# A decoder trunk's 31-tap conv: one of its two channel groups moved from VectorE to GpSimd

## The chip, the cores and the metric

The kernel runs on one core of one Trainium2 chip. That core has TensorE (PE in the profile, matmuls and transposes), VectorE (DVE), ScalarE (ACT), GpSimd (POOL, which also issues the indirect gathers) and SyncE (SP, which issues the other DMAs). The metric is the device time of one execution in microseconds (us), lower is better.

## What is computed

Two layers over 256 tokens of 1024 features: a mixer (attention branches, a conv branch, a pooling branch), a cross-attention into 256 memory tokens, and an expert layer in which each token picks 128 of 16,384 single-neuron experts and needs one row of `u` and one of `v` for each. The conv branch is the one that changes:

```python
def _conformer_conv(a, b, conv_w, conv_b, ln_g, ln_b, pw_w, pw_b):
    h = a * jax.nn.sigmoid(b)
    h = jnp.pad(h, ((0, 0), (CONV_WIDTH - 1, 0), (0, 0)))      # CONV_WIDTH = 31
    h = lax.conv_general_dilated(h, conv_w[:, None, :], window_strides=(1,), padding='VALID', ...,
                                 feature_group_count=D_CONV) + conv_b      # D_CONV = 256, depthwise
    h = jax.nn.silu(_layernorm(h, ln_g, ln_b))
    return h @ pw_w + pw_b
...
# _peer, for each token: act = gelu(h . u[ic]); out = sum over experts of (gate * act) * v[ic]
```

## The kernel before

The work is cut into token tiles of 128 and runs in five stages, one after the other with a barrier between. A stage does the dense work (mixer, cross-attention, routing to experts) of one tile of one layer, and at the same time the expert work of the tile before. The first stage has dense work only; the second to fourth have both (the second also projects the memory of layer 2); the last has expert work only.

**Experts.** A stage with experts serves 128 "rows": row k is, for each of the 128 tokens, its k-th expert, 128 descriptors of 8 KB (`u` and `v` together), 1 MB in all. GpSimd gathers a row into one of 10 slots of `uv_rows` (`gather`, L503) and then writes gate times identity into that slot's `diag` (`spread_gate`, L497). VectorE takes the dot product with `u` (L548), ScalarE applies gelu (L1021) and scales `diag` (L1028), TensorE multiplies `diag` with `v` and accumulates in `acc_pe` (L1300). When TensorE has finished row k, the semaphore `slots_free` lets GpSimd gather row k + 10. Rows go in batches of two.

**Dense work.** Each engine runs the steps of a written list (`FIRST_PLAN`, `MEM_PLAN` for the second stage, `PLAN` for the third and fourth, `LAST_PLAN`). Between steps stand batches of expert rows; `spread` hands out how many, in proportion to the numbers in `LENGTH`, and TensorE gets them one batch later than VectorE. TensorE results go through four PSUM banks. SyncE streams 2 MB weight blocks (`blocks`) into two places.

**The conv.** `conv_in` (VectorE, L657 and L660) makes `hc`, channels on the partitions: two groups g of 128 channels, each with 30 old and 128 new tokens. Steps `conv0` to `conv7` run `conv_taps` (L671, L674): 31 taps, for each both groups in turn, 62 instructions of 128x128 f32 a stage. An instruction waits for the one before the last (`settle(1)`), which wrote the same group. After `conv7` VectorE raises `conv_out`; TensorE's step `conv_norm` waits for it and transposes both groups of `conv` into the bank of job "CT". VectorE's `conv_norm` (L808 to L813) takes mean and variance from that bank.

GpSimd has no dense work. In the first stage it waits for the first expert indices (`first_routed`) and then gathers 10 rows; in the others it alternates `gather` and `spread_gate`, waiting for `slots_free` each time.

Of the kernel before, what the change touches and what calls it, by code (L numbers as in the profile page):

```python
# [11 lines left out]
ALU = mybir.AluOpType  # L12
# [3 lines left out]
P = 128  # L16
# [11 lines left out]
CONV_W = 31  # L28
# [38 lines left out]
for _name, _w in (("causal", S), ("cadd", NC), ("cvalid", NC), ("cur", 4 * P), ("prev", 4 * NC), ("flag", 1)):  # L67
# [36 lines left out]
BANKS = 4  # L104

SPARE_SLOT = 4
FIRST_PLACES = [2, 3, 4, 0, 1] * 3 + [2, 0, 3, 4, 1]
# [47 lines left out]

LENGTH = {"mix_norm": 4, "ab": 4, "zq": 4, "zk1": 4, "zk2": 4, "conv_in": 0, "conv": 2, "rope": 3, "branch_gates": 0,
          "sel_exps": 0, "win_exps": 0, "sel_values": 4, "win_values": 4, "turn_kv": 5, "rank": 3, "rank_more": 2, "rank_pairs": 3, "rank_pairs_more": 3, "look_up": 3, "look_up_more": 3,
# [30 lines left out]
for _bits in (10, 20):  # L188
# [11 lines left out]
    "x_mixed", "x_attended", "norm_var", "norm_rstd", "xs_max", "xs_probs", "experts_ranked", "mem_gained",  # L200
    "rope_reduced", "zeroed", "routed",

# [11 lines left out]
def build_program(nc, a):  # L214
    with ExitStack() as ctx:
        def sb(name, shape, dt=F32):
            return ctx.enter_context(nc.sbuf_tensor(name, shape, dt))
# [30 lines left out]
        ident = sb("ident", [P, P])  # L248
        zero = sb("zero", [P, P])
        roots = sb("roots", [P, 3])  # L250
# [62 lines left out]
        def stage(dense, experts, mem_layer=None, first=False, last=False):  # L313
# [52 lines left out]
            def wait_drained(eng, job):  # L366

                eng.wait_ge(drained[at[job] % BANKS], at[job] // BANKS + 1)
# [53 lines left out]
            with nc.Block(no_gpsimd_drain=not last) as block:  # L422
# [71 lines left out]
                def _(pool):  # L494
# [6 lines left out]
                    def gather(k, earlier=served):  # L501
# [4 lines left out]
                                landed[slot_of(k, earlier)], 16)  # L506

                    if first:

                        pool.wait_ge(sems["first_routed"], 1)  # L510
                        pool.wait_ge(sems["mem_g_kept"], 16)
# [10 lines left out]
                    else:  # L522

                        for k in range(ROWS, PAIRS):
                            if k % (PAIRS // 4) == 0:
                                pool.wait_ge(sems["gates_ready"], k // (PAIRS // 4))
                            pool.wait_ge(sems["slots_free"], k - ROWS + 1)
                            gather(k)
                            spread_gate(k)
                    if not first and not last:  # L530

# [8 lines left out]
                def _(dve):  # L540
                    v = nc.vector
# [110 lines left out]
                    def conv_in():  # L652
# [10 lines left out]
                        drain(ins, "AB")  # L663
                        wait_drained(dve, "AB")

                    def conv_taps(lo, hi):
                        for k in range(lo, hi):
                            for g in range(2):
                                step.settle(1)
                                if k == 0:  # L670
                                    ins = v.tensor_scalar(conv[:, g, :], hc[:, g, 0:P], small("cw", g * CONV_W, 1),  # L671
                                                          small("cb", g, 1), ALU.mult, ALU.add)
                                else:
                                    ins = v.scalar_tensor_tensor(out=conv[:, g, :], in0=hc[:, g, k:k + P],  # L674
                                                                 scalar=small("cw", g * CONV_W + k, 1),
                                                                 in1=conv[:, g, :], op0=ALU.mult, op1=ALU.add)
                                step.mark(ins)
                        step.settle()
                        if hi == CONV_W:
                            dve.sem_inc(sems["conv_out"], 1)  # L680

# [608 lines left out]
                def _(pe):  # L1290
# [246 lines left out]
                    def conv_norm():  # L1537
                        pe.wait_ge(sems["conv_out"], 1)
                        turn("CT", [conv[:, g, :] for g in range(2)])

# [231 lines left out]
```

## Time and profile before

| | us |
|---|---|
| median of 3 runs | 1773.12 (1773.02 to 1773.52) |
| the profiled execution | 1783.3 |
| its span in the trace | 1781.5 |

| engine | busy us | share of the span |
|---|---|---|
| TensorE | 1351.1 | 76% |
| VectorE | 1099.9 | 62% |
| GpSimd | 665.8 | 37% |
| ScalarE | 515.7 | 29% |

Of the 697 MB that the DMA moves, 537 MB are the 512 gathered rows. The profile cuts the span into 40 slices of 44.5 us. In the first five the DMA moves 394, 275, 172, 155 and 235 GB/s; from the sixth on 377 to 423, in most slices 420. Busy time tells little here by itself: what counts is whether the engine of a stretch holds up the gathers, and whether the gathers already fill the DMA.

### The profile page before, as it was taken

The numbers are of one execution on the slowest core, as the hardware profiler recorded it, in microseconds if no ns is written. First come the engines' busy times: TensorE is split into PE (matmuls) and PEld (weight loads), VectorE is DVE, ScalarE is ACT, GpSimd is POOL, SyncE is SP. The second block draws the span as 40 slices with busy tenths as digits, with TensorE's granted clock in tenths as the row PEclk, the third lists the DMA queues.
The fourth block names the chain that finished last, engine by engine and source line by source line (L and its number), as shares of the span: only waits on it lengthen the run. The fifth ranks groups of instructions, "written<-read, shape, count | busy, mean of one in ns | idle before, by whom it ended". The sixth has DMA issues, their size and how long they took to land. (4 is left out here: it accounts for less than half of the span.)

```text
span 1781.5 us, 22728 instructions
## 1 busy us (share of the span) xinstructions
PE 1351.1 (76%) x8310; PEld 690.7 (39%) x8310; DVE 1099.9 (62%) x2760; ACT 515.7 (29%) x1295; POOL 665.8 (37%) x1028
## 2 busy tenths in 40 slices
PE   8999976679999857676888677767888766555565
PEld 4856842234564533222354343223354431111111
DVE  5510488985343748798444758798544768954444
ACT  3421232253312222225232222225332223221112
POOL 0000224434334334445333444344433445555541
PEclk9999987779999979878889889787989986787768
DMA  9643599999999999999999999999999999999996
GB/s 394 275 172 155 235 384 423 384 377 421 423 423 414 422 420 423 421 421 421 422 422 418 422 413 420 422 393 421 422 422 420 422 419 421 419 420 421 422 421 249
DMA packets 87232, 696.57 MB, mean 391 GB/s; under 512 B 10064, under 2 KB 10192, under 8 KB 11728
## 3 DMA queue, kind: packets, MB, share of 16 engines
q0 software_dynamic: 73728, 536.90, 72.7%
q1 hardware_dynamic: 13392, 158.21, 21.6%
q8 instruction: 66, 1.08, 0.2%
q14 instruction: 46, 0.38, 0.1%
HBM read 692.97 MB, written 2.10 MB: 390 GB/s over the span
## 5 line engine op out<-in xcount | busy, mean ns | idle before, releaser
L503 POOL DMA_INDIRECT uv_rows<-uv_in,idx x512 | 506.4, 989 | 1073.2 <-PE acc_pe L1300 828.9
L1300 PE MATMUL acc_pe<-uv_rows,diag 64*64 64x512 f32 x4096 | 620.9, 735 | 328.0 <-ACT diag L1028 311.5
L548 DVE CUSTOM_DVE_ANT_0 uv_rows<-uv_rows,h_ps 128x1024 f32<-128x1024 f32 x512 | 608.4, 1218 | 246.8 <-DMA uv_rows<-uv_in,idx 235.0
L1300 PEld LDWEIGHTS acc_pe<-uv_rows,diag 64*64 64x64 f32 x4096 | 155.4, 155 | 701.9 <-ACT diag L1028 482.0
L1021 ACT ACTIVATE gelu_b<-act_b,h_scale 128x2 f32<-128x2 f32 x255 | 75.1, 295 | 761.5 <-DVE act_b L548 741.8
L1327 PEld LDWEIGHTS bank<-h_t,w_ring 128*128 128x128 f32 x1472 | 167.8, 193 | 22.5 <-issue 20.3
L1327 PE MATMUL bank<-h_t,w_ring 128*128 128x128 f32 x1472 | 172.9, 278 | 3.0 <-issue 1.9
L1327 PE MATMUL bank<-w_ring,h_t 128*128 128x512 f32 x352 | 159.6, 607 | 5.5 <-ACTq L1069 5.5
L497 POOL TENSOR_TENSOR diag<-ident_st,gate 128x64 f32<-128x64 f32 x512 | 159.1, 311 | 10.0 <-DVE gate L937 0.5
L1028 ACT ACTIVATE diag<-diag,gelu_b 128x64 f32<-128x64 f32 x510 | 149.6, 340 | 8.3
L1066 ACT ACTIVATE area<-bank 128x512 f32<-128x512 f32 (+2 forms) x77 | 43.2, 561 | 240.8 <-PE bank L1327 166.5
L820 DVE TENSOR_TENSOR xs<-xs,bank 128x512 f32<-128x512 f32 x16 | 11.0, 687 | 157.9 <-PE bank L1327 157.9
L1327 PEld LDWEIGHTS bank<-w_ring,h_t 128*128 128x128 f32 x352 | 66.5, 194 | 98.2 <-issue 90.8
L674 DVE SCALAR_TENSOR_TENSOR conv<-hc,smalls,conv 128x128 f32<-128x128 f32 x240 | 68.7, 356 | 0.4
L1322 PE MATMUL bank<-ident,area 128*128 128x128 f32 x216 | 38.0, 331 | 31.4 <-ACT area L1041 20.4
L1021 ACT ACT_TABLE_LOAD x40 | 51.3, 1283 | 1.8
L1322 PEld LDWEIGHTS bank<-ident,area 128*128 128x128 f32 x216 | 30.9, 172 | 51.5 <-issue 22.6
L580 DVE TENSOR_TENSOR h_t<-bank,smalls 128x512 f32<-128x512 f32 x24 | 15.8, 688 | 43.8 <-PE bank L1322 32.9
L548 DVE DVE_READ_ACCUMULATOR2_ANT act_b<- 128x1 f32 x512 | 42.2, 82 | 0.0
L856 DVE MAX8 half_v<-area 128x8 f32<-128x128 f32 x128 | 28.0, 280 | 21.4 <-ACTq L1069 21.2
L1327 PEld LDWEIGHTS bank<-h_t,uv_rows 128*128 128x128 f32 x320 | 36.2, 192 | 1.0 <-issue 1.0
L1327 PE MATMUL bank<-h_t,uv_rows 128*128 128x128 f32 x320 | 36.4, 275 | 0.0
(213 smaller groups left out, 1203.6 us busy)
## 6 DMA issues: line engine op xcount, KB each, us to landing
w_ring<-blocks_in SPq DMA_DIRECT2D x57, 2048.0 KB
uv_rows<-blocks_in SPq DMA_DIRECT2D x11, 2048.0 KB, 14.3
uv_rows<-uv_in,idx POOLq DMA_INDIRECT x512
w_ring<-blocks_in SPq DMA_DIRECT2D x3, 1024.0 KB
zq_kept<-blocks_in SPq DMA_DIRECT2D x2, 1024.0 KB, 8.2
tcon<-tile_consts_in SPq DMA_DIRECT2D x4, 432.5 KB, 12.3
xs<-x_in SPq DMA_DIRECT2D x2, 512.0 KB, 17.0
uv_rows<-blocks_in SPq DMA_DIRECT2D x1, 1024.0 KB, 9.3
```

The costliest lines, as they stand in the source:

```text
L497: nc.gpsimd.tensor_tensor(diag[:, slot_of(k, earlier), :], ident_st[:, :], gate[:, k:k + 1].to_broadcast([P, HT]), ALU.mult).then_inc(sems ...
L503: nc.gpsimd.indirect_dma_start(uv_rows[:, slot_of(k, earlier), :, :].rearrange("p a n -> p (a n)"), None, a["uv"], bass.IndirectOffsetOnAx ...
L548: v.tensor_tensor_reduce(u_row, u_row, h_ps[:, :], 1.0, 0.0, ALU.mult, ALU.add, act_b[:, k // B % AHEAD, k % B:k % B + 1]).then_inc(sems[" ...
L580: ins = v.tensor_tensor(h_t[:, 4 * i:4 * i + 4, :], bank_of(job)[:, :].rearrange("p (c t) -> p c t", c=4), small(gain, 4 * i, 4).unsqueeze ...
L674: ins = v.scalar_tensor_tensor(out=conv[:, g, :], in0=hc[:, g, k:k + P], scalar=small("cw", g * CONV_W + k, 1), in1=conv[:, g, :], op0=ALU ...
L856: step.mark(v.max(top[:, g, lo], values(g)))
L1021: s.activation(gelu_b[:, b % AHEAD, :], act_b[:, b % AHEAD, :], ACT.Gelu_apprx_tanh, scale=h_scale[:, 0:1]).then_inc(sems["gelu_done"], 1)
L1028: s.activation(diag[:, slot_of(k), :], diag[:, slot_of(k), :], ACT.Copy, scale=gelu_b[:, b % AHEAD, k % B:k % B + 1]).then_inc(sems["diag_ ...
L1066: drain(s.activation(out, src, func, **kw), job)
L1300: mm = pe.matmul(acc_pe[c * HT:(c + 1) * HT, r * BLK:(r + 1) * BLK], diag[tok, slot_of(k), :], uv_rows[tok, slot_of(k), 1, c * BLK:(c + 1) ...
L1322: mm = pe.transpose(out[:, i * P:(i + 1) * P], src, ident[:, :])
L1327: mm = pe.matmul(out, lhs, rhs, start=(i == 0), stop=(i == len(pairs) - 1))
```

## The change

- The taps of group 1 go to GpSimd (`conv_tap`): for each tap a multiply into a new buffer `tap` and an add into `conv[:, 1, :]`, both 128x128 f32, each waiting for the one before by the new semaphore `pool_taps`. GpSimd's first tap waits for `conv_in_ready`, which VectorE raises behind `conv_in`.
- In the first stage all 31 taps stand ahead of the first gather. In stages two to four tap k stands behind gather 26 + k and its `spread_gate`. In the last stage nothing changes.
- VectorE keeps the 31 taps of group 0. In stages two to four even taps go into `conv[:, 0, :]` and odd ones into `conv_u[:, 0, :]`, with `settle(1)`, and one more instruction adds the two. In the first stage there is one sum and each tap waits for the one before (`settle(0)`).
- TensorE's `conv_norm` also waits for `pool_taps` to reach 62.
- `LENGTH["conv"]` goes from 2 to 1, so `spread` hands out the rows anew: of 321 units the dense steps now have 313. `zero` shrinks from 128 columns to 8.

```diff
-LENGTH = {... "conv_in": 0, "conv": 2, ...
+LENGTH = {... "conv_in": 0, "conv": 1, ...
...
+                    def conv_tap(k):
+                        out, w = conv[:, 1, :], small("cw", CONV_W + k, 1).to_broadcast([P, P])
+                        if k == 0:
+                            pool.wait_ge(sems["conv_in_ready"], 1)
+                            nc.gpsimd.tensor_tensor(out, hc[:, 1, 0:P], w, ALU.mult).then_inc(sems["pool_taps"], 1)
+                            pool.wait_ge(sems["pool_taps"], 1)
+                            nc.gpsimd.tensor_tensor(out, out, small("cb", 1, 1).to_broadcast([P, P]),
+                                                    ALU.add).then_inc(sems["pool_taps"], 1)
+                            pool.wait_ge(sems["pool_taps"], 2)
+                            return
+                        nc.gpsimd.tensor_tensor(tap[:, :], hc[:, 1, k:k + P], w, ALU.mult).then_inc(
+                            sems["pool_taps"], 1)
+                        pool.wait_ge(sems["pool_taps"], 2 * k + 1)
+                        nc.gpsimd.tensor_tensor(out, out, tap[:, :], ALU.add).then_inc(sems["pool_taps"], 1)
+                        pool.wait_ge(sems["pool_taps"], 2 * k + 2)
                     if first:
+                        for k in range(CONV_W):
+                            conv_tap(k)
                         pool.wait_ge(sems["first_routed"], 1)
...
                             gather(k)
                             spread_gate(k)
+                            if not last and TAPS_FROM <= k < TAPS_FROM + CONV_W:     # TAPS_FROM = 26
+                                conv_tap(k - TAPS_FROM)
...
                     def conv_taps(lo, hi):
+                        sums = [conv[:, 0, :], conv[:, 0, :] if first else conv_u[:, 0, :]]
                         for k in range(lo, hi):
+                            out, w = sums[k % 2], small("cw", k, 1)
+                            step.settle(0 if first else 1)
...
                         if hi == CONV_W:
+                            if not first:
+                                step(v.tensor_tensor(sums[0], sums[0], sums[1], ALU.add))
                             dve.sem_inc(sems["conv_out"], 1)
...
                         pe.wait_ge(sems["conv_out"], 1)
+                        pe.wait_ge(sems["pool_taps"], 2 * CONV_W)
                         turn("CT", [conv[:, g, :] for g in range(2)])
```

GpSimd in the first stage, before: the first gathers stand right behind the start.

```order
L1760 MEMSET const-uint8-127 128x1
L493 UNCONDITIONAL_BRANCH [waits barrier_Pool_Activation_PE_DVE_SP_gather]
L503 DMA uv_rows<-uv_in,idx 128x2048 [waits mem_g_kept,first_routed]
L503 DMA uv_rows<-uv_in,idx 128x2048 x5
L503 DMA uv_rows<-uv_in,idx 128x2048 [waits bank_filled3]
```

And now (L515, L517, L521 and L524 are `conv_tap`, L505 is `gather`):

```order
L495 UNCONDITIONAL_BRANCH [waits barrier_Pool_Activation_PE_DVE_SP_gather]
L515 ISA
L515 TENSOR_TENSOR conv<-hc,smalls 128x128 [waits conv_in_ready]
L517 TENSOR_TENSOR conv<-conv,smalls 128x128 [waits pool_taps]
L521 TENSOR_TENSOR tap<-hc,smalls 128x128 [waits pool_taps]
L524 TENSOR_TENSOR conv<-conv,tap 128x128 [waits pool_taps]
...
L505 DMA uv_rows<-uv_in,idx 128x2048 [waits mem_g_kept,first_routed,pool_taps]
```

62 tap instructions, a chain, stand between the start and the first gather; the pair L521, L524 comes 30 times.

GpSimd in the second stage, from the end of its untouched part on (L505 `gather`, L499 `spread_gate`):

```order
L505 DMA uv_rows<-uv_in,idx 128x2048 [waits slots_free]
L499 TENSOR_TENSOR diag<-ident_st,gate 128x64
L515 TENSOR_TENSOR conv<-hc,smalls 128x128 [waits conv_in_ready]
L517 TENSOR_TENSOR conv<-conv,smalls 128x128 [waits pool_taps]
L505 DMA uv_rows<-uv_in,idx 128x2048 [waits slots_free,pool_taps]
L499 TENSOR_TENSOR diag<-ident_st,gate 128x64
L521 TENSOR_TENSOR tap<-hc,smalls 128x128
L524 TENSOR_TENSOR conv<-conv,tap 128x128 [waits pool_taps]
```

Each of 31 gathers now has two tap instructions ahead of the next gather; before, every gather followed straight on the `spread_gate` of the one before.

TensorE in the second stage around `conv_norm`, before (L1300 is the work on expert rows, L1322 the transposes):

```order
L1300 MATMUL acc_pe<-uv_rows,diag 64x512 x3
L1322 MATMUL bank<-ident,conv 128x128 [waits bank_drained2,conv_out]
L1322 MATMUL bank<-ident,conv 128x128
L1300 MATMUL acc_pe<-uv_rows,diag 64x512 [waits diag_done]
L1300 MATMUL acc_pe<-uv_rows,diag 64x512 x3
...
L1322 MATMUL bank<-ident,area 128x128 [waits bank_drained3,win_exp]
```

And now (L1329 and L1351 are the same two):

```order
L1329 MATMUL acc_pe<-uv_rows,diag 64x512 x3
L1351 MATMUL bank<-ident,conv 128x128 [waits bank_drained2,pool_taps,conv_out]
L1351 MATMUL bank<-ident,conv 128x128
L1351 MATMUL bank<-ident,area 128x128 [waits bank_drained3,win_exp]
L1351 MATMUL bank<-ident,area 128x128 x3
```

The transposes of `conv` stand behind rows 0 to 47 in both, now wait for GpSimd as well, and the 16 transposes of the window attention stand directly behind them, where the two matmul groups of rows 48 and 49 stood.

## Rows read from the trace of the kernel before

**Rows 1.** Busy time by stretch: TensorE, its weight loads, VectorE, ScalarE, GpSimd, clock, DMA share, GB/s.

```profile
0.00:200.00 200.00, 182.70 (x976) 129.01 (x977) 71.29 (x227) 58.40 (x121) 0.20 (x4) 0.98 0.58 233
236.00:260.00 24.00, 22.52 (x135) 12.96 (x135) 22.49 (x74) 7.20 (x17) 8.38 (x14) 1.00 0.94 352
328.00:340.00 12.00, 12.00 (x124) 5.33 (x116) 10.08 (x28) 3.52 (x12) 5.12 (x8) 0.88 0.73 276
372.00:404.00 32.00, 24.84 (x188) 12.91 (x184) 28.38 (x60) 18.57 (x46) 15.37 (x24) 0.89 0.95 358
1168.00:1184.00 16.00, 15.13 (x131) 6.15 (x131) 15.21 (x40) 3.75 (x13) 6.28 (x10) 0.70 0.91 342
1600.00:1740.00 140.00, 81.92 (x452) 18.53 (x448) 68.79 (x113) 24.70 (x84) 71.70 (x112) 0.73 1.01 421
```

**Rows 2.** Timeline of GpSimd: start, us, instruction, idle before it and what ended it.

```profile
200.75 1.11 POOL L503 DMA_INDIRECT uv_rows<-uv_in,idx  x1 [200.31 <-DVE idx L928]
```

**Rows 3.** Timeline of TensorE, first stage, at `conv_norm`.

```profile
74.53 0.38 PE L1322 MATMUL bank<-ident,conv 128*128 128x128 f32 x2
...
78.14 1.88 PE L1327 MATMUL bank<-kv_t,q_t 64*128 64x128 f32 x16 [1.76 <-DVE area L813]
```

**Rows 4.** Timeline of VectorE, first stage.

```profile
29.80 0.60 DVE L671 TENSOR_SCALAR conv<-hc,smalls 128x128 f32<-128x128 f32 x2
30.32 7.81 DVE L674 SCALAR_TENSOR_TENSOR conv<-hc,smalls,conv 128x128 f32<-128x128 f32 x28
38.16 4.50 DVE L643 TENSOR_TENSOR uv_rows<-uv_rows,fixed 128x2048 f32<-128x2048 f32 x2
...
51.14 5.34 DVE L715 TENSOR_TENSOR area<-kv_t,smalls 64x128 f32<-64x128 f32 x16 [6.07 <-ACTq L1069]
...
64.99 0.69 DVE L739 SCALAR_TENSOR_TENSOR area<-bank,tcon 128x512 f32<-128x512 f32 x1 [3.51 <-PE bank L1327]
```

**Rows 5.** The page's costliest groups: the taps (busy us, mean ns, idle before).

```profile
L674 DVE SCALAR_TENSOR_TENSOR conv<-hc,smalls,conv 128x128 f32<-128x128 f32 x240 | 68.7, 356 | 0.4
```

**Rows 6.** Timelines: a VectorE instruction, the ten GpSimd ones that it releases, and GpSimd alternating.

```profile
215.17 0.19 DVE L937 TENSOR_TENSOR gate<-gate,st 128x32 f32<-128x32 f32 x1
215.45 2.55 POOL L497 TENSOR_TENSOR diag<-ident_st,gate 128x64 f32<-128x64 f32 x10 [0.53 <-DVE gate L937]
...
1575.37 0.30 POOL L497 TENSOR_TENSOR diag<-ident_st,gate 128x64 f32<-128x64 f32 x1
1575.83 0.98 POOL L503 DMA_INDIRECT uv_rows<-uv_in,idx  x1 [0.16 <-issue]
```

**Rows 7.** Timelines of VectorE and GpSimd, second stage: two instructions that overlap.

```profile
255.83 0.69 DVE L920 TENSOR_TENSOR area<-area 128x512 f32<-128x512 f32 x1
256.01 0.66 POOL L497 TENSOR_TENSOR diag<-ident_st,gate 128x64 f32<-128x64 f32 x1
```

**Rows 8.** Timelines, second stage: eight taps beside GpSimd's work, and eight with GpSimd idle.

```profile
335.41 2.52 DVE L674 SCALAR_TENSOR_TENSOR conv<-hc,smalls,conv 128x128 f32<-128x128 f32 x8
336.33 0.30 POOL L497 TENSOR_TENSOR diag<-ident_st,gate 128x64 f32<-128x64 f32 x1
...
345.31 2.19 DVE L674 SCALAR_TENSOR_TENSOR conv<-hc,smalls,conv 128x128 f32<-128x128 f32 x8
```

**Rows 9.** Timelines of GpSimd, TensorE and VectorE, second stage, at `conv_norm`.

```profile
389.55 0.97 POOL L503 DMA_INDIRECT uv_rows<-uv_in,idx  x1 [4.88 <-PE acc_pe L1300]
390.54 0.31 POOL L497 TENSOR_TENSOR diag<-ident_st,gate 128x64 f32<-128x64 f32 x1
390.90 0.69 PE L1322 MATMUL bank<-ident,conv 128*128 128x128 f32 x2
...
392.66 1.99 PE L1300 MATMUL acc_pe<-uv_rows,diag 64*64 64x512 f32 x8 [1.07 <-ACT diag L1028]
```

**Rows 10.** Timeline of GpSimd, second stage: the longest wait of this stretch.

```profile
333.87 0.98 POOL L503 DMA_INDIRECT uv_rows<-uv_in,idx  x1 [9.19 <-PE acc_pe L1300]
```

**Rows 11.** Busy time by stretch, as rows 1, while gathers 26 to 56 are issued.

```profile
280.00:392.00 112.00, 77.28 (x505) 34.43 (x497) 97.06 (x257) 39.48 (x107) 44.02 (x67) 0.77 0.97 397
715.00:806.00 91.00, 61.51 (x421) 23.85 (x413) 78.38 (x213) 24.83 (x66) 40.62 (x61) 0.80 1.01 422
```

More of the change, by code:

```diff
@@ L104 @@
 BANKS = 4
+TAPS_FROM = 26
 SPARE_SLOT = 4
@@ L153 @@
              "first_out"]
-LENGTH = {"mix_norm": 4, "ab": 4, "zq": 4, "zk1": 4, "zk2": 4, "conv_in": 0, "conv": 2, "rope": 3, "branch_gates": 0,
+LENGTH = {"mix_norm": 4, "ab": 4, "zq": 4, "zk1": 4, "zk2": 4, "conv_in": 0, "conv": 1, "rope": 3, "branch_gates": 0,
           "sel_exps": 0, "win_exps": 0, "sel_values": 4, "win_values": 4, "turn_kv": 5, "rank": 3, "rank_more": 2, "rank_pairs": 3, "rank_pairs_more": 3, "look_up": 3, "look_up_more": 3,
@@ L200 @@
     "x_mixed", "x_attended", "norm_var", "norm_rstd", "xs_max", "xs_probs", "experts_ranked", "mem_gained",
-    "rope_reduced", "zeroed", "routed",
+    "rope_reduced", "zeroed", "routed", "conv_in_ready", "pool_taps",
     "scalar_step", "norm_squares", "norm_std", "x_normed", "z_copied", "gate_exp", "b_exp", "q_turned",
@@ L248, in build_program @@
         ident = sb("ident", [P, P])
-        zero = sb("zero", [P, P])
+        zero = sb("zero", [P, 8])
+        tap = sb("tap", [P, P])
         roots = sb("roots", [P, 3])
@@ L664, in conv_in @@
                         wait_drained(dve, "AB")
+                        dve.sem_inc(sems["conv_in_ready"], 1)
                     def conv_taps(lo, hi):
+                        sums = [conv[:, 0, :], conv[:, 0, :] if first else conv_u[:, 0, :]]
                         for k in range(lo, hi):
[L668 to L677, printed above, removed]
+                            out, w = sums[k % 2], small("cw", k, 1)
+                            step.settle(0 if first else 1)
+                            if k == 0:
+                                ins = v.tensor_scalar(out, hc[:, 0, 0:P], w, small("cb", 0, 1), ALU.mult, ALU.add)
+                            elif k == 1 and not first:
+                                ins = v.tensor_scalar(out, hc[:, 0, k:k + P], w, None, ALU.mult)
+                            else:
+                                ins = v.scalar_tensor_tensor(out=out, in0=hc[:, 0, k:k + P], scalar=w, in1=out,
+                                                             op0=ALU.mult, op1=ALU.add)
+                            step.mark(ins)
                         step.settle()
                         if hi == CONV_W:
+                            if not first:
+                                step(v.tensor_tensor(sums[0], sums[0], sums[1], ALU.add))
                             dve.sem_inc(sems["conv_out"], 1)
```

## The prediction

> **What bounds the kernel now.** I read the stretches first, because the kernel changes its limit once. Up to 200 us no gather has been issued: GpSimd's first one starts at 200.75 and was released by the first indices [rows 2]. In these 200 us the DMA is 58% busy and TensorE 182.7 of 200 us [rows 1]. This first stage is TensorE's chain, and a microsecond that TensorE loses there is lost at the end.
>
> After it the limit is the DMA. In the last stage, with no dense work, it runs at 421 GB/s and a share of 1.01 for 140 us [rows 1]; that is its full rate here. Where VectorE is busiest the rate is often the same: from 715 to 806 us VectorE is busy 78.4 of 91 us and the DMA still moves 422 GB/s [rows 11]. A faster VectorE can give back only what the DMA idles. A stretch of t us at r GB/s has lost t x (1 - r/421): 3.9 us in 236 to 260, 4.1 in 328 to 340, 4.8 in 372 to 404, all in the second stage, and 3.0 in 1168 to 1184 in the fourth [rows 1]. Only the third of these has the conv ahead of it; the second ends as the conv begins, and is the row loop standing still behind other steps (GpSimd waits 9.19 us for TensorE [rows 10]).
>
> **VectorE's side.** The 240 taps took 68.7 us, 0.286 each since they overlap, so 62 are 17.7 us a stage [rows 5]. In stages two to four 31 remain, 8.9, and one add of about 0.35: 8.5 us less a stage. In the first stage each tap waits for the one before. Its mean duration is 0.356 [rows 5]; with some 0.02 between two (estimate) that is 31 x 0.38 = 11.8 instead of 17.3 (62 at the pitch of 7.81/28 = 0.279 [rows 4]): 5.5 us less, and that is worth nothing, since TensorE does not wait for the taps there and VectorE waits 3.51 us for TensorE right behind them [rows 3, 4].
>
> **GpSimd's side: one instruction.** The trace has no 128x128 one, so I bound it by the 128x64 `spread_gate`: 0.30 us if size cost nothing, 0.60 if all of it did. One row splits it: this one began at 256.01 during a two-input VectorE instruction, which ended at 256.52, and ended at 256.67 [rows 7]. So 0.15 us of it is the pass over 64 columns, and 0.15 comes ahead. For 128 columns that is 0.15 + 0.30 = 0.45 us, which I take. To it comes the wait for the one before. `gate` was ready at 215.36 and the released instruction started at 215.45, 0.09 later [rows 6]; a gather behind a wait started 0.16 after the end of the instruction ahead [rows 6]. I take 0.09 because the same kind of instruction follows; 0.16 to 0.30 is the upper end. Period 0.54 us (0.33 to 0.90); a tap is two, 1.08 us.
>
> **First stage.** `hc` is ready at 29.80, and TensorE wants both groups at 74.53 [rows 3, 4]: 44.7 us. GpSimd needs 62 x 0.54 = 33.5. While VectorE runs `mem_gain`, two instructions with two inputs from SBUF, it stands still for 4.5 us [rows 4]; for meeting the shorter ones I add 1.5. The last tap ends at 29.8 + 39.5 = 69.3, 5.2 us early. TensorE does not wait: 0. GpSimd has nothing else to do until 200.75, so nothing is queued behind. In return VectorE's taps are slowed: eight taps beside GpSimd's work took 2.52 us and eight alone 2.19 [rows 8]. With 128 columns and GpSimd always at work, 15 taps cost at most 15 x (0.38 + 0.30) = 10.2 us instead of 8.4 up to `mem_gain`, which starts at most 1.8 us late. I cost that at nothing, since TensorE is still on its own matmuls then; if that cover were gone it would be the 1.8 us.
>
> The same two rows bear on a rule. By the Trainium skill (SBUF — State Buffer, "Who interferes with whom") VectorE instructions with two SBUF inputs and GpSimd ones that read SBUF exclude each other for a whole instruction. The trace agrees for a long VectorE instruction [rows 7], and not for short ones [rows 8]: the GpSimd instruction amid eight taps kept its 0.30 us, and the taps paid 0.33. What the full rule would make of the first stage is the second rival below.
>
> **GpSimd in stages two to four.** A gather and its `spread_gate` come every 1.46 us when slots are free (0.98 + 0.02 + 0.30 + 0.16, [rows 6]). A tap behind them makes it about 2.58 (1.08, with a longer wait ahead of the next gather). In the third stage gathers 26 to 56 take the 91 us of the row, 3.0 each; the 112 us in the second hold 33 (67 instructions, two a gather), 3.4 each [rows 11]. GpSimd goes from 40.6 busy us of 91 to 74: it is not the pacer, but it no longer catches up quickly. After the wait at 333.87 [rows 10] six gathers followed at 1.46; at 2.58 they just match the DMA, which takes 2.49 for 1.05 MB at 421 GB/s. I charge 0.8 us for such bursts (about 5% of 15 us; at least 0, at most 6 x 1.12 = 6.7 if nothing else were in flight). What is queued behind a late tap is the next gather, and ten slots stand against that.
>
> **TensorE's new wait.** In the second stage the last tap stands behind gather 56 and its `spread_gate`, which ended at 390.85. It would end at 391.9; TensorE came to `conv_norm` at 390.90 [rows 9]. TensorE waits 1.0 us, but it stood idle for 1.07 right behind, on ScalarE [rows 9]: free. Its window transposes now come ahead of rows 48 and 49; that delays two slots and is part of the halving below. In stages three and four `conv_norm` stands ten rows later than gather 56 needs, some 25 us, so nothing.
>
> **The sum.** Of the 4.8 us lost in 372 to 404 I let VectorE's 8.5 us win back half, 2.4: the other half is waits of VectorE for TensorE and ScalarE, GpSimd's hold on the port and the moved rows (ends 0 and 4.8). First stage 0, bursts +0.8, stages three and four 0, the smaller `zero` and the new spread of rows 0 (either sign, 1 us). Together -1.6 us. The profiled execution took 1783.3 us and should take 1781.7; the median is 10.2 us below it and moves by as much: 1773.1 - 1.6 = **1771.5 us**. A difference under 0.2%, 3.5 us, cannot be told from no change.
>
> **Rivals.**
> 1. *The last tap is late in the first stage* (slower). TensorE waits on `pool_taps`, and that time is lost whole. It decides from a period of (44.7 - 6.0)/62 = 0.62 us, against 0.54. At 0.45 + 0.30 it is 0.75: the chain takes 52.5 us, a stall of 7.8, and 1771.5 + 7.8 = 1779.3. For it: 62 dependent instructions in a chain that the trace never shows. Against: the 0.09 of rows 6.
> 2. *Every meeting with VectorE costs a whole instruction.* In the first stage GpSimd would stand for 31 taps x 0.35 = 10.9, `mem_gain` 4.5, the 16 instructions at 51.14 5.3, some 22 with the rest: last tap at 85, stall 10.8, total 1782.3. Against it: [rows 8]. (It is the time by the Trainium skill's rule.)
> 3. *VectorE's relief counts in full* (faster): 4.8 in the second stage and, since the new spread puts one more batch behind `cmp_in` ahead of TensorE's next step, up to 3.0 in the fourth [rows 1], nothing lost to bursts: 1765.3 to 1768.3, say 1767. For it: VectorE is busy 28.4 of 32 us there.
> 4. *GpSimd paces the gathers* in stages two to four. From 1.5 us a tap on its period passes 3.0 [rows 11]; 31 x 0.1 to 0.3 in each of three stages would be 9 to 28 us less what the ten slots hide. At 1.08 it does not.
>
> **How the numbers follow.** Forecast 0.50; late tap 0.19; full exclusion 0.04; full relief 0.25; GpSimd as pacer 0.02. Faster by over 0.2%: full relief, 0.25, and 0.01 from the forecast's low end. Slower: 0.19 + 0.04 + 0.02 = 0.25, less 0.02 for a late tap by under 3.5 us, 0.23. The same: 0.51. The range goes from 1766.0 (most of the full relief) to 1779.5 (the late tap at 0.75).
>
> **What would show it.** Right: in the first stage GpSimd's tap instructions at a pitch near 0.54 us, the last one ending by 70, and TensorE's transposes of `conv` at 74.5 with no wait; the first gather at 200.7; VectorE's taps about 8.5 us shorter a stage; the DMA at 421 GB/s as before, and 372 to 404 a little above 358. Wrong: a pitch over 0.62; transposes of `conv` later than 74.6; a first gather later than 201; stretches below 415 GB/s in 715 to 806, where there are none now.

## The result: slower by 0.25%

| | before | after |
|---|---|---|
| median, six runs each | 1773.32 us | 1779.43 us |
| lowest and highest | 1771.76 to 1780.54 | 1776.70 to 1780.32 |
| the profiled execution | 1783.3 (ahead of the prediction), 1772.37 (again, below) | 1780.32 |

The ratio is 1.0025, with a 95% interval of 1.0013 to 1.0037: 2 to 7 us slower. The two medians lie further apart, 6.1 us; the ratio is worked out from all the runs, and before's go from 1771.76 to 1780.54. I had forecast 1.6 us faster.

One thing has to be said about the trace of before. Its execution took 1783.3 us, longer than any of some 100 timed later (1770.59 to 1780.54). So the kernel before was run and profiled once more; that execution took 1772.37 us (span 1770.6), and below it stands for before. Busy time by stretch, columns as in [rows 1], first the kernel after:

```profile
0.00:200.00 200.00, 182.59 (x983) 128.74 (x984) 69.83 (x198) 58.97 (x122) 31.94 (x66) 0.99 0.58 233
236.00:260.00 24.00, 22.51 (x147) 12.80 (x147) 22.60 (x71) 9.36 (x21) 10.38 (x16) 1.00 1.01 422
328.00:340.00 12.00, 9.74 (x86) 6.25 (x84) 9.71 (x26) 4.00 (x11) 10.04 (x19) 0.92 0.96 403
372.00:404.00 32.00, 24.39 (x177) 13.04 (x177) 23.98 (x51) 22.35 (x54) 18.41 (x33) 0.89 0.90 335
...
1600.00:1740.00 140.00, 81.06 (x448) 18.50 (x448) 69.01 (x113) 24.70 (x84) 71.58 (x113) 0.74 1.01 421
```

And two of the same stretches in the second trace of before:

```profile
328.00:340.00 12.00, 8.88 (x76) 4.34 (x72) 11.78 (x37) 3.55 (x9) 6.72 (x11) 0.87 0.99 422
372.00:404.00 32.00, 29.88 (x205) 18.80 (x202) 25.12 (x56) 20.89 (x52) 16.79 (x27) 0.86 0.96 391
```

The first stage and the last are as before. In the second stage, from 372 to 404 us, the DMA moves 335 GB/s, which loses 32 x (1 - 335/421) = 6.5 us, against 2.3 us at 391. The length of a stage (from VectorE's dot product of its row 0 to that of the next stage) tells where all of it went. This table is worked out from the start times in the traces, one execution of each kernel, in us; the kernels are those of the next section:

| kernel | first gather | second stage | third | fourth | last, to the end |
|---|---|---|---|---|---|
| before (e0) | 198.4 | 420.6 | 400.6 | 403.6 | 326.5 |
| before, the first trace (1783.3 us) | 200.8 | 425.3 | 405.4 | 396.4 | 328.8 |
| after | 200.5 | 430.1 | 399.2 | 402.3 | 326.8 |
| after, old LENGTH (e1) | 200.0 | 420.2 | 401.6 | 402.6 | 327.6 |
| before, new LENGTH (e2) | 200.8 | 428.7 | 400.9 | 401.4 | 326.6 |
| after, no late taps (e3) | 200.6 | 425.3 | 400.7 | 399.5 | 329.8 |
| after, old spread in the second stage (e4) | 201.0 | 421.4 | 401.8 | 399.7 | 328.7 |
| before, one batch moved (e5) | 199.6 | 425.2 | 404.7 | 399.8 | 326.7 |
| after, that batch moved back (e6) | 201.7 | 422.0 | 401.9 | 401.2 | 327.4 |

The second stage is 9.5 us longer, and nothing else by more than the executions differ (the first gather comes at 198.4 to 201.7 in all nine). The two rows of before show how far one kernel's stages can lie apart in two executions, 4.7 us in the second; a stage length is a hint, and the verdicts below go by the timed runs. The first question was what of the change acts in the second stage alone.

From 344 to 376 us the DMA moves 400 GB/s in the kernel after and 421 in e0, from 376 to 408 it moves 342 and 391. In the first of these stretches the new waits stand just ahead of VectorE's step `cmp_out`. Timeline of VectorE, second stage (start, us, instruction, idle before it and what ended it), the kernel after. L808 is the end of the step `cmp_probs`, L702 the taps, L816 `cmp_out`, L571 the dot products of rows:

```profile
349.67 0.37 DVE L808 TENSOR_TENSOR p_cmp<-p_cmp,tcon 128x128 f32<-128x128 f32 x1
...
352.52 0.48 DVE L702 SCALAR_TENSOR_TENSOR conv<-hc,smalls,conv 128x128 f32<-128x128 f32 x1
...
358.17 0.69 DVE L816 TENSOR_TENSOR area<-bank,st 128x512 f32<-128x512 f32 x1 [4.73 <-PE bank L1356]
358.90 1.22 DVE L571 CUSTOM_DVE_ANT_0 uv_rows<-uv_rows,h_ps 128x1024 f32<-128x1024 f32 x1
```

TensorE and GpSimd there:

```profile
350.09 0.33 PE L1351 MATMUL bank<-ident,p_cmp 128*128 128x128 f32 x1 [2.87 <-DVE p_cmp L808]
355.99 2.07 PE L1356 MATMUL bank<-cmp_vb,area 128*128 128x512 f32 x2 [5.57 <-ACTq L1098]
357.99 3.69 PE L1329 MATMUL acc_pe<-uv_rows,diag 64*64 64x512 f32 x16
```

```profile
352.93 0.45 POOL L524 TENSOR_TENSOR conv<-conv,tap 128x128 f32<-128x128 f32 x1
360.79 0.97 POOL L505 DMA_INDIRECT uv_rows<-uv_in,idx  x1 [7.40 <-PE acc_pe L1329]
```

And the same three places in the second trace of before (there `cmp_out` is L787, the taps L674, the rows L548 and L1300):

```profile
352.48 1.22 DVE L548 CUSTOM_DVE_ANT_0 uv_rows<-uv_rows,h_ps 128x1024 f32<-128x1024 f32 x1
...
354.77 2.31 DVE L674 SCALAR_TENSOR_TENSOR conv<-hc,smalls,conv 128x128 f32<-128x128 f32 x8
...
357.69 0.69 DVE L787 TENSOR_TENSOR area<-bank,st 128x512 f32<-128x512 f32 x1 [0.17 <-PE bank L1327]
```

```profile
350.80 3.45 PE L1300 MATMUL acc_pe<-uv_rows,diag 64*64 64x512 f32 x16
356.38 1.20 PE L1327 MATMUL bank<-cmp_vb,area 128*128 128x512 f32 x2 [2.13 <-ACTq L1069]
```

Between `cmp_probs` and `cmp_out` ScalarE loads a table and does eight exponentials, 350.40 to 355.74 in the kernel after, and TensorE's values for `cmp_out` wait for it. Before, a batch of two rows stood in this gap on VectorE (352.48) and on TensorE (350.80). After, none does: VectorE is idle for 4.73 us, TensorE for 5.57, no slot comes free, and GpSimd issues no gather from 352.08 to 360.79. The new `LENGTH` moved that batch from behind `conv4` to behind `cmp_out`. So the theory was: **S**, the new spread of rows costs it, in the second stage; the rival **P**: the taps behind the gathers do (slots refilled later, the port, TensorE's new wait).

### The profile page after: what moved, and what is told of

Read it like the earlier page. It is cut to its first block and busy times, and to the rows that moved or that the text cites. A ratio compares the mean times of both kernels' runs of the same rounds, so it can differ in the third digit from the quotient of the medians.

```text
span 1778.5 us, 22955 instructions
## 1 busy us (share of the span) xinstructions
PE 1352.5 (76%) x8310; PEld 690.9 (39%) x8310; DVE 1083.8 (61%) x2639; ACT 520.8 (29%) x1299; POOL 773.6 (43%) x1276
## 3 DMA queue, kind: packets, MB, share of 16 engines
q8 instruction: 66, 1.08, 0.2%
## 5 line engine op out<-in xcount | busy, mean ns | idle before, releaser
L505 POOL DMA_INDIRECT uv_rows<-uv_in,idx x512 | 501.7, 980 | 921.2 <-PE acc_pe L1329 729.1
L1329 PE MATMUL acc_pe<-uv_rows,diag 64*64 64x512 f32 x4096 | 624.4, 739 | 320.3 <-ACT diag L1057 304.1
L571 DVE CUSTOM_DVE_ANT_0 uv_rows<-uv_rows,h_ps 128x1024 f32<-128x1024 f32 x512 | 610.5, 1218 | 288.6 <-DMA uv_rows<-uv_in,idx 277.3
L1329 PEld LDWEIGHTS acc_pe<-uv_rows,diag 64*64 64x64 f32 x4096 | 156.1, 155 | 693.4 <-ACT diag L1057 472.3
L499 POOL TENSOR_TENSOR diag<-ident_st,gate 128x64 f32<-128x64 f32 x512 | 161.0, 315 | 9.6
L1351 PE MATMUL bank<-ident,area 128*128 128x128 f32 x216 | 35.6, 314 | 40.2 <-ACT area L1070 20.6
L524 POOL TENSOR_TENSOR conv<-conv,tap 128x128 f32<-128x128 f32 x120 | 60.2, 502 | 9.4
L521 POOL TENSOR_TENSOR tap<-hc,smalls 128x128 f32<-128x128 f32 x120 | 51.7, 431 | 2.4
L1351 PEld LDWEIGHTS bank<-ident,area 128*128 128x128 f32 x216 | 28.4, 162 | 54.8 <-issue 19.9
L571 DVE DVE_READ_ACCUMULATOR2_ANT act_b<- 128x1 f32 x512 | 42.0, 82 | 0.0
```

Source lines behind the costliest of these rows:

```text
L499: nc.gpsimd.tensor_tensor(diag[:, slot_of(k, earlier), :], ident_st[:, :], gate[:, k:k + 1].to_broadcast([P, HT]), ALU.mult).then_inc(sems ...
L505: nc.gpsimd.indirect_dma_start(uv_rows[:, slot_of(k, earlier), :, :].rearrange("p a n -> p (a n)"), None, a["uv"], bass.IndirectOffsetOnAx ...
L521: nc.gpsimd.tensor_tensor(tap[:, :], hc[:, 1, k:k + P], w, ALU.mult).then_inc(sems["pool_taps"], 1)
L524: nc.gpsimd.tensor_tensor(out, out, tap[:, :], ALU.add).then_inc(sems["pool_taps"], 1)
L571: v.tensor_tensor_reduce(u_row, u_row, h_ps[:, :], 1.0, 0.0, ALU.mult, ALU.add, act_b[:, k // B % AHEAD, k % B:k % B + 1]).then_inc(sems[" ...
L1329: mm = pe.matmul(acc_pe[c * HT:(c + 1) * HT, r * BLK:(r + 1) * BLK], diag[tok, slot_of(k), :], uv_rows[tok, slot_of(k), 1, c * BLK:(c + 1) ...
```

## The experiments

Each ratio is to the kernel before on the same chip, with its 95% interval; a thousandth is 1.8 us.

**e0: the kernel before, unchanged.**

> The kernel before, unchanged, once more. Its first profiled execution took 1783.3 us where the timed ones took 1773, so its trace may hold some 10 us that the usual execution does not have. Every theory expects a ratio of 1.000 and times of 1772 to 1774 us. If a trace of a usual execution is caught, the first stage should be shorter than in the first trace, where TensorE's matmuls came 0.7 us apart at 209 to 212 us.

1775.3 us, ratio 1.0003 [0.9993, 1.0013]. A difference of one thousandth is the limit of what these runs tell.

**e1: the change, with the old LENGTH.**

```diff
-LENGTH = {... "conv": 1, ...
+LENGTH = {... "conv": 2, ...
```

> The changed kernel with LENGTH of conv back at 2: the rows stand between the steps as before, the taps stay where the change put them. Theory P (the taps behind the gathers cost the time): as slow as the changed kernel, ratio 1.0025, some 1778 us. Theory S (the new spread of the rows costs it): ratio 1.000, 1773 us.

1775.68 us, 1.0010 [1.0001, 1.0020]; second stage 420.2 us. Nearer to S than to P, but the interval leaves room for up to two thousandths of the taps' own.

**e2: the kernel before, with the new LENGTH alone.**

```diff
-LENGTH = {... "conv": 2, ...
+LENGTH = {... "conv": 1, ...
```

> The kernel before with LENGTH of conv at 1 and nothing else. Theory P: ratio 1.000, 1773 us. Theory S: 1.0025, some 1778 us.

1779.04 us, 1.0024 [1.0014, 1.0034]; second stage 428.7. One number in a table, with every instruction of the conv left where it was, makes the kernel as slow as the whole change does (1.0025).

**e3: the change, without GpSimd's taps in the second to fourth stages.**

```diff
-                            if not last and TAPS_FROM <= k < TAPS_FROM + CONV_W:
+                            if False:
...
-                        pe.wait_ge(sems["pool_taps"], 2 * CONV_W)
+                        if first:
+                            pe.wait_ge(sems["pool_taps"], 2 * CONV_W)
```

> The changed kernel without GpSimd's 31 taps in stages two to four (that part of the computation is left out there; TensorE does not wait for them), VectorE with half the taps and the new spread as in the change. Theory P: the delay is gone and VectorE's relief is left, ratio 0.998 to 1.000, 1769 to 1773 us. Theory S: as slow as the changed kernel or a little faster, ratio 1.001 to 1.0025, 1775 to 1778 us.

1776.84 us, 1.0017 [1.0006, 1.0027]. Against the whole change (1.0025), taking the late taps away gives back less than a thousandth, within the noise; most of the loss stays. The second stage is 425.3 us long, and GpSimd's waits there are the ones of the spread:

```profile
341.50 0.97 POOL L505 DMA_INDIRECT uv_rows<-uv_in,idx  x1 [5.34 <-PE acc_pe L1329]
...
359.31 0.97 POOL L505 DMA_INDIRECT uv_rows<-uv_in,idx  x1 [10.86 <-PE acc_pe L1329]
```

So S holds, by e2 above all, and P falls as the main cause. The next four kernels ask which of the moved batches it is, and what the rest of the change is worth.

**e4: the change, with the old spread in the second stage only.**

```diff
+LENGTH["conv"] = 2
 MEM_TURNS = spread(MEM_PLAN, NB - 2)
+LENGTH["conv"] = 1
```

> The change with the second stage's rows spread by the old LENGTH (conv 2) and only the third and fourth stages' by the new one. If the loss sits in the second stage's spread, the time is that of the change with the old LENGTH everywhere: ratio to the kernel before 1.000 to 1.001 (1774 to 1776 us here), second stage 420 to 421 us long from VectorE's row 0 to the next row 0. Rival: the loss comes from the third and fourth stages' spread, or from any departure from the old one; then 1.002 to 1.003.

1772.92 us, 0.9990 [0.9981, 0.9999]; second stage 421.4. The third and fourth stages' spread costs nothing. It is the fastest of the kernels that compute everything, 1.6 us below before's 1774.54 in the same runs, at the edge of what can be told.

**e5: the kernel before, with one batch moved.**

```diff
-MEM_TURNS = spread(MEM_PLAN, NB - 2)
+MEM_TURNS = spread(MEM_PLAN, NB - 2, {"conv4": -1, "conv5": -1})
```

(`spread` adds such a number to `due` of the named step. Counted with the one that VectorE serves at the start of the stage, 20 batches instead of 21 now stand ahead of the end of `conv4` and `conv5`, and 21 ahead of that of `cmp_out` as before.)

> The kernel before with one thing changed: in the second stage the batch of rows that stood behind conv4 stands behind cmp_out. Theory: VectorE then does conv4, conv5 and cmp_out's wait for TensorE and ScalarE with no row between, and row 40's dot product comes 4 to 7 us later; if this one batch is the whole cause, the ratio is 1.002 to 1.0025 (1778 to 1779 us) and the second stage 426 to 429 us long. Rival: the loss comes from the later moves (no batch between conv_norm and wo1 where one stood, 1 batch less ahead of each of xa_norm, xo0, mem_kv0), and this kernel is 1.000 (within 0.001) with a second stage of 421.

1778.01 us, 1.0024 [1.0014, 1.0034]; second stage 425.2, a little under the 426 to 429 expected. In the kernel before, two rows served after the step `cmp_out` instead of before it cost as much as the whole new `LENGTH` (e2). VectorE and GpSimd at the place:

```profile
351.50 4.41 DVE L674 SCALAR_TENSOR_TENSOR conv<-hc,smalls,conv 128x128 f32<-128x128 f32 x16
...
359.80 0.69 DVE L787 TENSOR_TENSOR area<-bank,st 128x512 f32<-128x512 f32 x1 [3.46 <-PE bank L1327]
```

```profile
348.09 0.31 POOL L497 TENSOR_TENSOR diag<-ident_st,gate 128x64 f32<-128x64 f32 x1
361.92 0.97 POOL L503 DMA_INDIRECT uv_rows<-uv_in,idx  x1 [13.51 <-PE acc_pe L1300]
...
386.62 0.97 POOL L503 DMA_INDIRECT uv_rows<-uv_in,idx  x1 [7.64 <-PE acc_pe L1300]
```

In the unchanged kernel two waits stand in place of the first, with two gathers between them:

```profile
353.09 0.97 POOL L503 DMA_INDIRECT uv_rows<-uv_in,idx  x1 [5.92 <-PE acc_pe L1300]
...
354.57 0.97 POOL L503 DMA_INDIRECT uv_rows<-uv_in,idx  x1 [0.18 <-issue]
...
362.24 0.98 POOL L503 DMA_INDIRECT uv_rows<-uv_in,idx  x1 [6.38 <-PE acc_pe L1300]
...
381.52 0.98 POOL L503 DMA_INDIRECT uv_rows<-uv_in,idx  x1 [7.64 <-PE acc_pe L1300]
```

The wait of 13.51 us uses up what is in flight and the DMA slows; waits of 5.92 and 6.38 don't do that. From 358 to 374 us (the next two rows: the unchanged kernel, then e5) that is 421 against 373 GB/s:

```profile
358.00:374.00 16.00, 12.97 (x88) 7.54 (x86) 12.64 (x25) 8.67 (x24) 7.66 (x12) 0.82 1.01 421
```

```profile
358.00:374.00 16.00, 12.96 (x86) 5.60 (x89) 11.32 (x19) 5.93 (x15) 7.68 (x12) 0.82 0.97 373
```

That is 16 x (1 - 373/421) = 1.8 us, not yet the 4.6 by which the stage is longer. Most of the rest goes at the next long wait, some 25 us later. Both kernels wait 7.64 us there, for the slot of row 56. In the unchanged one row 55 landed at 383.7, 2.2 us after row 56 was issued (381.52); in e5 it landed at 386.7, just as row 56 was issued (386.62), so that nothing else was left in flight. The DMA does 302 GB/s from 380 to 388 us in the unchanged kernel and 198 from 384 to 392 in e5: 2.3 against 4.2 us lost. Here a long wait made the next one dearer.

**e6: the change, with that batch alone put back.**

```diff
-MEM_TURNS = spread(MEM_PLAN, NB - 2)
+MEM_TURNS = spread(MEM_PLAN, NB - 2, {"conv4": 1, "conv5": 1})
```

> The change with its new LENGTH, and only that one batch put back behind conv4 in the second stage; all other batches stand as in the change. If that batch is the cause: ratio 1.000 to 1.001, second stage 420 to 422 us. If the later moves are: 1.002 to 1.003 as the change, second stage 427 to 430.

1776.04 us, 1.0008 [1.0000, 1.0017]; second stage 422.0 instead of 430.1. VectorE's wait at `cmp_out` is 2.14 us, GpSimd's longest one there 4.38. So in the changed kernel this batch is worth 1.7 thousandths, 3 us.

It isn't all of it. e4 differs from e6 in nothing but the other moved batches of the second stage, and took 3.1 us less in the same runs (1772.92; the difference of the means is 3.2 us, 1.8 to 4.6 with 95%). The traces show where: at `conv_norm`, from 384 to 400 us, the DMA moves 417 GB/s in e4 (the next row) and 320 in e6 (the one after it), 3.8 us lost.

```profile
384.00:400.00 16.00, 13.90 (x116) 7.91 (x116) 13.10 (x27) 11.58 (x23) 9.28 (x15) 1.00 1.01 417
```

```profile
384.00:400.00 16.00, 13.92 (x120) 8.99 (x120) 12.02 (x24) 11.67 (x23) 9.82 (x17) 0.99 0.89 320
```

In e6, as in the change, TensorE has rows 48 and 49 behind its window transposes instead of ahead of them, and row 58 is gathered into the slot of row 48: at 389.98 us, when row 57 had 1.4 us left to its landing, against 386.07 and 7.1 us left in e4. But row 56 already came with less left, 2.9 us against 6.2. Which of the moved batches costs this was not tried. On the kernel before, where e5 alone costs what all of them cost (e2), the others add nothing that can be told.

**e7: VectorE's relief alone** (the old LENGTH, and the two edits of e3).

> The change with the old LENGTH and without GpSimd's taps in the second to fourth stages (group 1 isn't computed there, TensorE doesn't wait for it): VectorE's relief of 8.5 us a stage alone, at no price. If my rival of the prediction (relief counted in full) was right about the relief and the taps behind the gathers took it back, this is 0.997 to 0.998 (1768 to 1770 us). If relief is worth nothing because the rows' chain waits for TensorE and ScalarE, it is 1.000 (within 0.001), as the change with the old LENGTH is (1.001).

1773.10 us, 0.9993 [0.9984, 1.0002]; second stage 420.0. Some 7 us less work for VectorE in each of three stages are worth between 3 us and nothing in all.

**e8: the mended change, with one more batch ahead of `cmp_in`.**

```diff
-TURNS = spread(PLAN, NB - 2)
+TURNS = spread(PLAN, NB - 2, {"look_up_more3": 1})
+LENGTH["conv"] = 2
-MEM_TURNS = spread(MEM_PLAN, NB - 2)
+MEM_TURNS = spread(MEM_PLAN, NB - 2, {"look_up_more3": 1})
+LENGTH["conv"] = 1
```

> The change with the second stage's old spread, and one batch moved from behind cmp_in to ahead of it (behind look_up_more3) in the second to fourth stages. In that kernel without the move the DMA still loses 4.3 us at 325 to 331 us and 3.2 at 1165 to 1171, both while VectorE does cmp_in's 16 instructions (5.4 us) with two or three batches of dot products behind them, so that GpSimd waits 8.17 and 5.69 us for a slot. If a batch ahead of cmp_in gives TensorE rows during these 5.4 us, half or more of the 7.5 us comes back: ratio 0.996 to 0.998 (1767 to 1771 us), second stage 418 to 420. Rival: TensorE's step cmp_hidden, which waits for cmp_in, comes 2.3 us later, and what is won ahead is lost there: 0.999 (within 0.001).

1775.11 us, 1.0001 [0.9992, 1.0010]: the rival, nothing won. TensorE, second stage (L1476 is `cmp_hidden`, L1331 the rows):

```profile
313.40 3.54 PE L1331 MATMUL acc_pe<-uv_rows,diag 64*64 64x512 f32 x16 [6.46 <-ACT diag L1059]
323.64 5.25 PE L1476 MATMUL bank<-w_ring,area 128*32 128x256 f32 x64 [6.70 <-DVE area L746]
```

The dot products come earlier, but TensorE gets its rows one batch later than VectorE (`LAG`), and in its own order the moved batch still stands behind `cmp_hidden`, for which it idles 6.70 us. GpSimd's wait there is 9.55 us, where e4's is 8.17. In the fourth stage, where TensorE had a batch to spare, the DMA went from 337 to 413 GB/s in 1161 to 1177, and the stage still took 401.2 us against 399.7.

**e9: the kernel before, with the new LENGTH for the third and fourth stages only** (the edit of e4, on the kernel before with `"conv": 1`).

> The kernel before with the new LENGTH for the third and fourth stages only. The change with the old spread in the second stage alone was 0.999; with the old spread everywhere 1.001. If those 2 thousandths come from the new spread of the third and fourth stages, this is 0.998 to 0.999 (1771 to 1773 us), the fourth stage 400 to 401 us long instead of 402.6 to 403.6. If they come from the spread together with the taps moved, or from chance, this is 1.000 (within 0.001).

1774.59 us, 0.9998 [0.9989, 1.0007]. The later stages' spread is worth nothing either way.

**e10: the kernel before, with that batch ahead of `conv4` instead of behind it.**

```diff
-MEM_TURNS = spread(MEM_PLAN, NB - 2)
+MEM_TURNS = spread(MEM_PLAN, NB - 2, {"cmp_probs": 1})
```

> The kernel before with the batch that stood behind conv4 put ahead of conv4, behind cmp_probs, in the second stage. Theory: what costs is that no row stands between cmp_probs and cmp_out, so that VectorE's wait at cmp_out (3.46 us), TensorE's (5.50) and ScalarE's (4.03) are empty and GpSimd waits 13.51 us for a slot; a batch anywhere between the two mends it: 1.000 (within 0.001), second stage 420 to 422 us. Rival: the row must come late, directly ahead of cmp_out: then this is 1.001 to 1.0025 and the second stage 424 or more.

1774.37 us, 0.9997 [0.9988, 1.0006]; second stage 420.3. What counts is that a batch stands between `cmp_probs` and `cmp_out`, not how near to `cmp_out` it stands. VectorE here:

```profile
355.43 4.76 DVE L674 SCALAR_TENSOR_TENSOR conv<-hc,smalls,conv 128x128 f32<-128x128 f32 x16
...
360.67 0.69 DVE L787 TENSOR_TENSOR area<-bank,st 128x512 f32<-128x512 f32 x1
```

No idle time stands at `cmp_out`: the rows and the taps fill what ScalarE needs.

The same explains why the new spread of the third and fourth stages costs nothing (e9). There too it takes the batch behind `conv4` away, but it puts one behind `cmp_probs`, where none stood. VectorE in the third stage of the kernel after, where `cmp_out` comes without a wait:

```profile
799.15 1.21 DVE L571 CUSTOM_DVE_ANT_0 uv_rows<-uv_rows,h_ps 128x1024 f32<-128x1024 f32 x1
...
804.83 0.69 DVE L816 TENSOR_TENSOR area<-bank,st 128x512 f32<-128x512 f32 x1
```

**e11: e4, with GpSimd's multiply done three times in each of 30 late taps.**

```diff
-                        nc.gpsimd.tensor_tensor(tap[:, :], hc[:, 1, k:k + P], w, ALU.mult).then_inc(
-                            sems["pool_taps"], 1)
-                        pool.wait_ge(sems["pool_taps"], 2 * k + 1)
+                        base = 2 * k + extra * (k - 1)        # extra: 0 in the first stage, else 2
+                        for j in range(1 + extra):
+                            nc.gpsimd.tensor_tensor(tap[:, :], hc[:, 1, k:k + P], w, ALU.mult).then_inc(
+                                sems["pool_taps"], 1)
+                            pool.wait_ge(sems["pool_taps"], base + 1 + j)
```

> The change with the second stage's old spread, and GpSimd's multiply done three times in each of 30 late taps (the result is the same): a tap is then 4 instructions of some 0.5 us, 2.0 us, and a gather with it 3.3 to 3.5. From a tap of 1.5 us on I said that GpSimd paces the gathers, which come every 3.0 us in the third stage and 3.4 in the second: 31 x 0.3 to 0.5 in the third and fourth stages is 9 to 15 us each, less what ten slots hide, so 1.005 to 1.012 (1783 to 1796 us), and TensorE waits at conv_norm in the third and fourth stages. Rival: the slots and GpSimd's waits for TensorE hide it, and it is under 1.003.

1793.88 us, 1.0115 [1.0100, 1.0131], and the second stage 434.0, the third 406.6, the fourth 404.5 (e4: 421.4, 401.8, 399.7). GpSimd in the third stage, a gather every 3.40 us:

```profile
749.36 0.97 POOL L507 DMA_INDIRECT uv_rows<-uv_in,idx  x1 [0.27 <-POOL conv L528]
750.35 0.30 POOL L501 TENSOR_TENSOR diag<-ident_st,gate 128x64 f32<-128x64 f32 x1
750.60 1.35 POOL L525 TENSOR_TENSOR tap<-hc,smalls 128x128 f32<-128x128 f32 x3
752.03 0.45 POOL L528 TENSOR_TENSOR conv<-conv,tap 128x128 f32<-128x128 f32 x1
752.76 0.97 POOL L507 DMA_INDIRECT uv_rows<-uv_in,idx  x1 [0.27 <-POOL conv L528]
```

The third and fourth stages, where TensorE has no new wait, are 4.8 us longer each: GpSimd as the pacer is real, and one tap of two instructions stands on the safe side of it. Where I expected TensorE to wait, in the third and fourth stages, it did not. It waited in the second, where the last tap is due soonest (that tap ended at 394.78; a wait for `pool_taps` shows as "issue"):

```profile
394.88 0.66 PE L1355 MATMUL bank<-ident,conv 128*128 128x128 f32 x2 [10.99 <-issue]
```

## Why the prediction was wrong, step by step

**The step that failed** is the last term of the sum: "the smaller `zero` and the new spread of rows 0 (either sign, 1 us)". It had no row behind it. It measured +0.0024 (e2, and e5 for one batch of it), 4.3 us: four times its bound, and the sign of the result. I had looked at what the new spread does at `cmp_in` in the fourth stage, for a rival on the fast side, and at TensorE's `conv_norm` in the second, where I took the delay of rows 48 and 49 for a part of the halved relief; not at the gaps in which VectorE waits for another engine.

The measured median, 1779.43, lies just inside my range of 1766.0 to 1779.5. That is luck: the upper end was there for a late tap in the first stage, which did not happen.

**The taps moved, without the spread** were -1.6 us in my sum. Three pairs of kernels differ in them alone: e1 and e0 (1.0010, 1.0003), the change and e2 (1.0025, 1.0024), e4 and e9 (0.9990, 0.9998). The differences are +0.7, +0.1 and -0.8 thousandths; their mean is 0 and each is uncertain by more than itself. -1.6 us is inside that, and so is 0.

**The first stage** went as forecast. GpSimd's instructions took 0.40 us (multiply) and 0.45 (add) and started 0.47 to 0.54 apart, 1.01 us a tap; I had 1.08. The last ended at 66.42, forecast 69.3:

```profile
65.48 0.40 POOL L521 TENSOR_TENSOR tap<-hc,smalls 128x128 f32<-128x128 f32 x1
65.96 0.46 POOL L524 TENSOR_TENSOR conv<-conv,tap 128x128 f32<-128x128 f32 x1
```

TensorE transposed `conv` at 74.55 with no wait (74.53 in [rows 3]), and the first gather started at 200.54 ([rows 2]: 200.75):

```profile
74.55 0.38 PE L1351 MATMUL bank<-ident,conv 128*128 128x128 f32 x2
```

So rivals 1 (the late last tap) and 2 (a whole instruction for every meeting) did not happen. What rival 2 needed would show here: VectorE's 14 taps beside GpSimd's kept GpSimd at 0.40 and 0.45 us, and were themselves stretched to 7.03/14 = 0.50 us, where I had allowed 0.38 to 0.68. (I had read one meeting out of [rows 8]; a second `spread_gate` began at 337.79 in that trace, before the eight taps ended at 337.93, so the 0.33 us there were not the price of one.) Eight taps at 67.65, when GpSimd had ended, took 0.39 each.

```profile
30.42 7.03 DVE L702 SCALAR_TENSOR_TENSOR conv<-hc,smalls,conv 128x128 f32<-128x128 f32 x14
...
67.65 3.12 DVE L702 SCALAR_TENSOR_TENSOR conv<-hc,smalls,conv 128x128 f32<-128x128 f32 x8
```

`mem_gain` started at 37.77 instead of 38.16, since half the taps were gone.

**VectorE's relief** was somewhat oversized and its worth was not there. Its scalar_tensor_tensor taps took 17.38 busy us in the second stage of before and 10.60 after, 17.43 and 9.84 in the third, 17.16 and 9.47 in the fourth: 6.8 to 7.7 less, and a little less again for the added instruction, where I had 8.5. In the second stage of the kernel after it went straight into the wait at `cmp_out`, which is 4.73 us where e2, with all the taps still on VectorE, has 3.45. The 4.8 us that I let it win back half of, in 372 to 404, were in part a feature of that one execution [rows 1]; in the second trace of before the same stretch loses 2.3. There the relief does show: from 376 to 408 the DMA moves 374, 391 and 388 GB/s in three kernels with all the taps on VectorE (the first trace, e0, e9) and 419 to 420 in the four with half of them and the old spread in this stage (e1, e4, e7, e8), though e10 has 421 with all of them. But these four second stages are 420.0 to 423.3 us long, e0's and e9's 420.6 and 419.8: what one stretch gains the whole stage does not. The relief alone, e7, is 0.9993 and 2.8 us at the end of its interval: rival 3 (relief in full, 4.8 to 7.8 us) fell.

**GpSimd behind the gathers.** A gather with a tap comes every 2.45 us when slots are free (I had 2.58): 343.69, 346.14, 348.58 in the kernel after. In e11, at 3.40, it is the pacer. Rival 4's threshold of 1.5 us a tap lies between the 1.0 us that cost nothing and e11's 1.9 or so that did; the runs don't place it more closely. The +0.8 us for bursts can't be told from 0.

**TensorE's new wait** in the second stage is 1.59 us (forecast 1.0), before the transposes of `conv` at 387.89, and the window transposes behind it wait 0.72 more for VectorE. The wait for `pool_taps` by itself costs little: with the old order of rows it is even longer, 2.23 us in e1 and in e4, and the DMA moves 420 and 417 GB/s from 384 to 400 there. It is e6, with waits of 1.36 and 0.73 and the new order, that loses 3.8 us in this stretch.

```profile
387.89 0.41 PE L1351 MATMUL bank<-ident,conv 128*128 128x128 f32 x2 [1.59 <-issue]
...
390.33 0.63 PE L1351 MATMUL bank<-ident,area 128*128 128x128 f32 x4 [0.72 <-DVE area L842]
```

**What stays open.** In the traces e5's second stage is 4.6 us longer than before's, e2's 8.1, while their times are equal (1.0024 both); each trace is of one execution, and before's own two differ by 4.7. The other moved batches cost 3.2 us in the changed kernel (e6 against e4) and nothing that can be told in the kernel before (e2 against e5), and no run says why they should differ. Whether the mended change (e4) is really faster than before, or equal, these runs don't settle: its interval ends at 0.9999.

## What to carry to other kernels

When a change also alters a number from which a schedule is computed, that number is a change of its own: list every piece of work that it moves, and price each by the wait beside which it stood. Work that fills the gap while another engine is awaited is worth up to the gap; the same work one step later is worth nothing. Here two rows out of 512, moved out of such a gap, cost the kernel before 1.0024, and putting them back won the changed one some 3 of its 4.4 us. And a stretch read from one profiled execution, above all one whose time is unlike the median, says where a kernel can lose time, not how much it loses.

## What the runs showed of the hardware

Two GpSimd instructions that met VectorE's `mem_gain` (two instructions, 4.69 us together, both inputs in SBUF) took 2.40 and 2.38 us instead of 0.40 and 0.45:

```profile
37.92 2.40 POOL L521 TENSOR_TENSOR tap<-hc,smalls 128x128 f32<-128x128 f32 x1
40.39 2.38 POOL L524 TENSOR_TENSOR conv<-conv,tap 128x128 f32<-128x128 f32 x1
```

Each ended some 0.3 us after the VectorE instruction that it met (40.06 the first, 42.46 the second): it stood still for the whole of it. Beside VectorE's taps of 128 columns the price lay on the other side: GpSimd kept 0.40 and 0.45 us in every instruction of the stretch, and VectorE's took 0.50 instead of 0.39. Both are instructions with two tensors from SBUF. By the Trainium skill (SBUF — State Buffer, "SBUF: two separate sides") a VectorE instruction with two SBUF inputs and a GpSimd one that reads SBUF exclude each other for a whole instruction, and the one that starts first goes ahead. For the long ones the trace agrees (`mem_gain` had started at 37.77, before the first GpSimd instruction that it held up). For the short ones it does not: the total that VectorE lost, 14 x 0.11 = 1.5 us while GpSimd did fifteen instructions, is some 0.10 for each of those, a quarter of its duration. Which part of a GpSimd instruction holds the port was not tried.
